# Seventeen matmuls of zeros ahead of the first product, in a gated-MLP layer with a convolutional FFN on eight cores

## The chip, the cores and the metric

The kernel runs on the eight cores of one Trainium2 chip (trn2), each core with 256 of the 2048 tokens. The time is that of the slowest core in microseconds (us); the engines are PE (TensorE matmuls), PEld (TensorE weight loads), DVE (VectorE), ACT (ScalarE), POOL (GpSimd) and SP (SyncE, which issues DMAs).

## What is computed

One layer of a decoder trunk: `x + mixer(rms_norm(x))`, then `+ conv_ffn(rms_norm(x))`, then a last RMSNorm. Cut to what matters here:

```python
def mixer_gmlp(h, w_in, b_in, v_norm_g, w_s, b_s, w_out):
    z = jax.nn.gelu(h @ w_in + b_in)          # h: 2048 x 1024, w_in: 1024 x 4096
    u, v = jnp.split(z, 2, axis=-1)
    v = rms_norm(v, v_norm_g)
    ...                                       # v mixed over chunks of 128 tokens by causal w_s, + b_s
    return (u * v) @ w_out

def conv_ffn(h, w_up, conv_w, conv_b, w_down):
    z = causal_dwconv(h @ w_up, conv_w) + conv_b
    g, v = jnp.split(z, 2, axis=-1)
    return (jax.nn.silu(g) * v) @ w_down
```

All inputs are float32, and every product is made of three matmuls: each operand is split into a high part in the reduced-precision fp32r format and the low rest, and high x high, high x low and low x high are summed in PSUM.

## The kernel before

The weights are cut into 114 panels of 128 x 1024 numbers (512 KB), and everything runs over them in order. SP loads panel p into `w_raw` (four buffers), ACT rounds it into `w_hi`, DVE subtracts to get `w_lo`, and PE multiplies with both. The program is written out by hand, engine by engine, with semaphores between the engines; each engine runs its own list in the order of the code.

The first stage computes v, the right half of `h @ w_in`, from panels 0 to 7 for two groups of 512 columns (f = 0, 1): for each k of 8 (128 input features) the 384 tokens of the core (its 256 and a chunk ahead of them, three chunks of 128) are the stationary operand and 512 columns of the panel the moving one. So each pair (k, f) takes 3 x 3 = 9 matmuls of 512 columns. The tokens `x` come in eight pieces `x[:, k, :]`, are multiplied by the gain and split into `xg` (tile operand_a), high and low. The RMS factor is applied later, so PE needs nothing but pieces of `x`, the gains and the panels to start.

To start early, panels 0 and 1 are loaded and split in two halves of 512 columns each. Function `v_first` (its matmuls are line 911) handles k = 0 and 1: 36 matmuls, 9 for each of (0, 0), (0, 1), (1, 0), (1, 1). Its waits at k = 0: for (0, 0) `xg` high (DVE, line 598), the high first half of the panel (ACT, line 364), `xg` low (DVE, line 590) and the low half (DVE, line 605); for (0, 1) the high second half (ACT, line 366, which waits for its own DMA) and its low part. From k = 2 on, `v_step` and `product` (line 807) do the work, and PE waits for whole panels (ACT line 319, DVE line 476).

What PE, DVE and ACT do before the first product: PE waits at once for `first_x_ready`. DVE fills `ones` and `minus_half` (lines 594 and 595, semaphore `constants`), then waits for the gains and x[0]. ACT starts the DMA of the gains, loads its function table and waits for `constants`.

PSUM bank 7 (`NORM_BANKS[0]`) and the tile `operand_b` are first used much later: the bank by `spread_norm` after k = 6, `operand_b` by the normalised activations after panel 8.

The tail after the last matmul squares, takes a root, scales and stores the result.

Of the kernel before, what the change touches and what calls it, by code (L numbers as in the profile page):

```python
# [15 lines left out]
P = 128  # L16
# [6 lines left out]
def program(nc, x_t, weights, scales, params, gate_bias, gate_w, v_bias, out_gain, out):  # L23
    f32 = mybir.dt.float32
# [40 lines left out]
    LAST_PANELS = 2  # L65
    HALF_COLS = COLS // 2
    Z_LAG = 2

    ctx = ExitStack()
    with ctx:  # L70
        def sb(name, shape, dt=f32):
            return ctx.enter_context(nc.sbuf_tensor(name, shape, dt))

        def sem(name):
            return ctx.enter_context(nc.semaphore(name))
# [13 lines left out]
        h_ffn = operand_a[:, :, 0:KT * WIDE].rearrange("p s (k n) -> p s k n", k=KT)  # L89

        operand_b = sb("operand_b", [P, 2, KT, WIDE], f32r)

        operand_c = sb("operand_c", [P, 2, CH * AW], f32r)
        v = operand_c[:, :, :].rearrange("p s (c f) -> p s c f", c=CH)
# [59 lines left out]
        ps = ctx.enter_context(nc.psum_tensor("ps", [P, 8, COLS], f32))  # L154
# [9 lines left out]
        SUM_BANKS, NORM_BANKS = (6, O_BANKS[6]), (7, O_BANKS[7])  # L164
# [31 lines left out]
        w_used = sem("w_used")  # L196

        constants = sem("constants")
        ident_made = sem("ident_made")
        ws_masked = sem("ws_masked")  # L200
        xg_hi_ready = sem("xg_hi_ready")
# [112 lines left out]
        def _(act):  # L314
# [57 lines left out]
            for p in range(PANELS):  # L372
# [52 lines left out]

                j = p - Z0 - Z_LAG
                if 0 <= j < UP:
# [45 lines left out]
        def _(dve):  # L473
# [111 lines left out]
            def x_lo(k):  # L585
                if k:
                    dve.wait_ge(xg_hi_ready, k)
                else:
# [2 lines left out]
                                               in1=xg[:, 0, k, :].bitcast(f32), op0=ALU.mult,  # L591
                                               op1=ALU.subtract).then_inc(xg_ready, 1)

            nc.vector.memset(ones[:, :], 1.0).then_inc(constants, 1)
            nc.vector.memset(minus_half[:, :], -0.5).then_inc(constants, 1)
            dve.wait_ge(gains_loaded, 16)
# [13 lines left out]
            for p in range(PANELS):  # L610
# [25 lines left out]

                j = p - Z0 - Z_LAG
                if 0 <= j < EARLY:
# [164 lines left out]
        def _(pe):  # L803
# [25 lines left out]
            def sum_squares(bank, squares_of, windows):  # L829
                for c, t in enumerate(windows):  # L830
                    mm = nc.tensor.matmul(ps[:, bank, c:c + 1], squares_of[:, t:t + P], ones[:, 0:1],  # L831
                                          start=True, stop=True)
                mm.then_inc(sums_done, 1)

            def spread_norm(bank):

                nc.tensor.matmul(ps[:, bank, 0:WIDE], ones[:, :], diag[:, :], start=True, stop=True).then_inc(norm_spread, 1)  # L837
# [45 lines left out]
            def v_step(p, f, k, t):  # L883
                for c in range(CH):
                    if k == 0 and f == 2:
                        pe.wait_ge(*((mean_ready, 1), (r_wide_ready, 1), (v_biased, 1))[c])
                    if k == 0 and f == 3:
                        pe.wait_ge(v_biased, c + 2)
                    mm = product(ps[:, v_bank(f, c), :], parts(xg, k, slice(c * P, (c + 1) * P)),
                                 weight_cols(p, t), k == 0, k == KT - 1)  # L890
                    if k == KT - 1 and not (f and c == CH - 1):
                        mm.then_inc(v_summed, 1)
                return mm


            def v_first(k, f):

                x_parts = [parts(xg, k, slice(c * P, (c + 1) * P)) for c in range(CH)]
                w_parts = weight_cols(k, f)
                if k:  # L900
                    pe.wait_ge(xg_hi_ready, k)
                else:
                    pe.wait_ge(first_x_ready, 1)
                pe.wait_ge((first_hi_ready, w_hi_ready)[f], k + 1)
                for n, (l, r) in enumerate(((0, 0), (1, 0), (0, 1))):
                    if n == 1:
                        pe.wait_ge(xg_ready, k + 1)
                    if n == 2:
                        pe.wait_ge((first_ready, w_ready)[f], k + 1)
                    for c in range(CH):  # L910
                        mm = nc.tensor.matmul(ps[:, v_bank(f, c), :], x_parts[c][l], w_parts[r],  # L911
                                              start=k == 0 and n == 0, stop=False)
                return mm


            for k in range(KT):
                for f in range(2):
                    if k < HALVED:
                        mm = v_first(k, f)
                        continue  # L920
                    pe.wait_ge(w_ready, k + 1)
                    pe.wait_ge(xg_ready, k + 1)
                    mm = v_step(k, f, k, f)
                mm.then_inc(w_used, 1)
                if k == SUM_AFTER:
                    pe.wait_ge(x_summed, Q)
                    sum_squares(SUM_BANKS[0], x_sq[:, 0, :], range(0, CH * P, P))
                if k == SUM_AFTER + 1:
                    pe.wait_ge(diag_ready, CH)
                    spread_norm(NORM_BANKS[0])  # L930
# [72 lines left out]
            for half in range(2):  # L1003
                for c in range(2):
# [4 lines left out]
                    for m in range(COLS // P):  # L1009
                        nc.tensor.matmul(ps[:, D_BANKS[half][c], m * P:(m + 1) * P],  # L1010
                                         x[:, half * (COLS // P) + m, (c + 1) * P:(c + 2) * P], ident[:, :],
                                         start=m == 0, stop=False, is_transpose=True)
# [88 lines left out]
```

## Time and profile before

| | us |
|---|---|
| three runs of the kernel before, median | 375.66 (375.39 to 376.02) |
| span of the profiled execution, slowest core (7) | 374.2 |
| spans of its eight cores | 372.7 to 374.2 |
| PE busy | 363.3 (97%) |
| first matmul on core 7 | 5.41 |

The span runs from the first to the last instruction of a core in one profiled execution; the time of a run has about 1.4 us around it. A timeline row gives the start of a merged group of like instructions, how long the group lasts, and its count. Matmuls are pipelined, so the pace of a group is read from the start of one group to the start of the next, divided by the count; the duration of a single one is longer than its share of the pace. Times count from the start of the span of the core in question.

### The profile page before, as it was taken

The page shows a single profiled execution, that of the slowest core. Times are in us where ns is not written, and L with a number is a line of the kernel's source. Part 1 is how long each engine was busy: PE and PEld are TensorE (multiplying, and loading weights), DVE is VectorE, ACT ScalarE, POOL GpSimd, SP SyncE. Part 2 cuts the span into 40 slices and gives each one's busy share as a digit, 9 for nine tenths or more (in the row PEclk, how much of TensorE's full clock was granted, in tenths as well). Part 3 has the DMA queues.
Part 4 walks back from the last instruction along what each step waited for, and adds up shares of the span by engine and source line. Part 5 has one row for each costly group of instructions (what it writes and reads, how often), then busy time and mean ns, then how long its engine had stood idle before and what let it go on. Part 6 is the DMA issues. An engine that isn't in the chain of part 4 may idle for free.

```text
span 374.2 us, 6332 instructions; the slowest of 8 cores (372.7 to 374.2 us)
## 1 busy us (share of the span) xinstructions
PE 363.3 (97%) x2484; PEld 337.2 (90%) x2484; DVE 266.8 (71%) x411; ACT 215.6 (58%) x349; POOL 41.3 (11%) x68
## 2 busy tenths in 40 slices
PE   4999999999999999999999999999999999999994
PEld 3888888898999999999999999999999998888882
DVE  2694459588777786655799999988888887445322
ACT  3762695888355536545486668666666655434413
POOL 1002103200223350011322000000000000000001
PEclk9999999999999999999999999999999999999999
DMA  7999333345556425556453455655555655565303
GB/s 182 321 289 287 141 115 112 112 170 163 176 167 226 146 85 175 211 176 213 153 199 126 156 193 201 220 194 202 174 171 184 202 174 173 175 204 180 116 2 112
DMA packets 19470, 65.29 MB, mean 174 GB/s; under 512 B 2288, under 2 KB 3696, under 8 KB 19312
## 3 DMA queue, kind: packets, MB, share of 16 engines
q1 hardware_dynamic: 19008, 64.34, 52.9%
q10 hardware_dynamic: 432, 0.53, 0.4%
q8 instruction: 20, 0.33, 0.4%
q14 instruction: 10, 0.08, 0.1%
HBM read 63.82 MB, written 1.05 MB: 173 GB/s over the span
## 4 chain that ended last, share of the span: by engine, by line
PE 96%; DMA 1%; issue 1%; DVE 0%; POOLq 0%; POOL 0%; DVEq 0%; SPq 0%; ACT 0%
PE ps L807 90%; PE ps L911 3%; PE ps L855 1%; DMA x<-x_t 1%; PE ps L856 1%; PE ps L1010 0%; PE ps L831 0%; PE ps L870 0%; PE ps L868 0%; PE ps L837 0%; POOLq L70 0%; POOL r_out L756 0%; DVE scratch L748 0%; PE ps L878 0%; DVE operand_a L598 0%
## 5 line engine op out<-in xcount | busy, mean ns | idle before, releaser
L476 DVE TENSOR_TENSOR w_lo<-w_raw,w_hi 128x1024 fp32r<-128x1024 f32 x112 | 138.7, 1241 | 69.7 <-ACT w_hi L319 69.4
L319 ACT ACTIVATE w_hi<-w_raw 128x1024 fp32r<-128x1024 f32 x112 | 118.0, 1057 | 96.2 <-PE ps L807 93.9
L807 PE MATMUL ps<-operand_a,w_hi 128*128 128x258 f32 x768 | 138.4, 282 | 0.0
L807 PEld LDWEIGHTS ps<-operand_a,w_hi 128*128 128x128 f32 x768 | 119.0, 189 | 0.0
L807 PE MATMUL ps<-operand_a,w_lo 128*128 128x258 f32 x384 | 108.8, 283 | 0.0
L807 PE MATMUL ps<-operand_b,w_hi 128*128 128x258 f32 x448 | 82.4, 285 | 0.0
L807 PEld LDWEIGHTS ps<-operand_a,w_lo 128*128 128x128 f32 x384 | 72.5, 189 | 0.0
L807 PEld LDWEIGHTS ps<-operand_b,w_hi 128*128 128x128 f32 x448 | 69.4, 189 | 0.3
L807 PE MATMUL ps<-operand_b,w_lo 128*128 128x258 f32 x224 | 63.3, 283 | 0.0
L807 PE MATMUL ps<-w_hi,operand_c 128*128 128x512 f32 x176 | 55.6, 395 | 0.0
L807 PE MATMUL ps<-w_hi,operand_a 128*128 128x512 f32 x168 | 53.2, 395 | 0.0
L807 PEld LDWEIGHTS ps<-operand_b,w_lo 128*128 128x128 f32 x224 | 42.3, 189 | 0.0
L807 PEld LDWEIGHTS ps<-w_hi,operand_c 128*128 128x128 f32 x176 | 33.2, 188 | 7.6
L807 PEld LDWEIGHTS ps<-w_hi,operand_a 128*128 128x128 f32 x168 | 31.9, 190 | 7.0
L807 PE MATMUL ps<-w_lo,operand_c 128*128 128x512 f32 x88 | 34.7, 394 | 0.0
L807 PE MATMUL ps<-w_lo,operand_a 128*128 128x512 f32 x84 | 33.2, 396 | 0.0
L574 DVE SCALAR_TENSOR_TENSOR scratch<-ps,par,scratch 128x256 f32<-128x256 f32 x64 | 30.9, 482 | 1.1
L807 PEld LDWEIGHTS ps<-w_lo,operand_c 128*128 128x128 f32 x88 | 16.6, 188 | 3.8
L762 POOL TENSOR_TENSOR normed<-x,r_wide 128x258 f32<-128x258 f32 x16 | 14.2, 894 | 47.6 <-DVE operand_b L510 26.5
L756 POOL TENSOR_TENSOR r_out<-mean_out,minus_half 128x1 f32<-128x1 f32 x2 | 1.1, 550 | 162.9 <-DVE mean_out L742 162.9
L807 PEld LDWEIGHTS ps<-w_lo,operand_a 128*128 128x128 f32 x84 | 15.8, 188 | 3.6
L437 ACT ACTIVATE scratch<-ps,par 128x256 f32<-128x256 f32 x32 | 17.5, 547 | 0.0
(100 smaller groups left out, 301.3 us busy)
## 6 DMA issues: line engine op xcount, KB each, us to landing
w_raw<-weights SPq DMA_DIRECT2D x112, 512.0 KB, 4.3
x<-x_t SPq DMA_DIRECT2D x8, 192.0 KB, 7.8
w_raw<-weights SPq DMA_DIRECT2D x4, 256.0 KB, 6.4
row<-v_bias SPq DMA_DIRECT2D x1, 1024.0 KB, 9.9
b_s<-gate_bias SPq DMA_DIRECT2D x1, 516.0 KB, 12.1
row<-out_gain SPq DMA_DIRECT2D x1, 512.0 KB, 6.8
out<-scratch ACTq DMA_DIRECT2D x2, 256.0 KB, 2.6
ws<-gate_w SPq DMA_DIRECT2D x1, 256.0 KB, 9.5
```

The lines of the kernel that those rows point to most:

```text
L319: nc.scalar.activation(w_hi[:, p % SPLIT, :], w_raw[:, p % RAW, :], ACT.Copy).then_inc(w_hi_ready, 1)
L437: nc.scalar.activation(conv[:, i % 2, h, :], src, ACT.Identity, scale=conv_w[:, HALO, j:j + 1], bias=conv_b[:, j:j + 1]).then_inc(conv_beg ...
L476: nc.vector.tensor_tensor(w_lo[:, p % SPLIT, :], w_raw[:, p % RAW, :], w_hi[:, p % SPLIT, :].bitcast(f32), ALU.subtract).then_inc(w_ready, 1)
L574: nc.vector.scalar_tensor_tensor(out=into, in0=src[:, tap:tap + TOKENS], scalar=conv_w[:, tap, j:j + 1], in1=into, op0=ALU.mult, op1=ALU.a ...
L756: nc.gpsimd.tensor_tensor(dst, src, minus_half[:, 0:src.shape[-1]], ALU.pow).then_inc(root_ready, 1)
L762: nc.gpsimd.tensor_tensor(normed[:, nth % 2, :], wide_x[:, nth % KT, :], r_wide[:, which, :], ALU.mult).then_inc(normed_ready, 1)
L807: mm = nc.tensor.matmul(out_ap, left[l], right[r], start=first and n == 0, stop=last and n == 2)
L855: nc.tensor.matmul(ps[:, mix_bank(i), at:at + 2 * P], v_hi, ws_own[:, c - 1, g], start=True, stop=False)
L856: mm = nc.tensor.matmul(ps[:, mix_bank(i), at:at + P], v_lo, ws_own[:, c - 1, g, 0, :], start=False, stop=True)
L911: mm = nc.tensor.matmul(ps[:, v_bank(f, c), :], x_parts[c][l], w_parts[r], start=k == 0 and n == 0, stop=False)
```

## The change

DVE first fills 256 columns of `operand_b` with zeros. PE waits for that and then runs seventeen matmuls with these zeros as both operands (the stationary one is their first 128 columns), 256 columns each, into bank 7, which nobody reads before it is overwritten. Then the first product follows with the waits that it had. Nothing else is changed or moved.

```diff
+    WARM_UPS, WARM_COLS = 17, HALF_COLS
...
         operand_b = sb("operand_b", [P, 2, KT, WIDE], f32r)
+        zeros = operand_b[:, 0, 0, 0:WARM_COLS]
...
+        zeros_made = sem("zeros_made")
...
+            nc.vector.memset(zeros.bitcast(f32), 0.0).then_inc(zeros_made, 1)
             nc.vector.memset(ones[:, :], 1.0).then_inc(constants, 1)
             nc.vector.memset(minus_half[:, :], -0.5).then_inc(constants, 1)
...
+            pe.wait_ge(zeros_made, 1)
+            for _ in range(WARM_UPS):
+                nc.tensor.matmul(ps[:, NORM_BANKS[0], 0:WARM_COLS], zeros[:, 0:P], zeros, start=True, stop=True)
+
             for k in range(KT):
                 for f in range(2):
                     if k < HALVED:
```

`HALF_COLS` is 256 and `P` is 128.

## Rows read from the trace of the kernel before

**Rows 1.** The page's head and its busy times by engine:

```profile
span 374.2 us, 6332 instructions; the slowest of 8 cores (372.7 to 374.2 us)
PE 363.3 (97%) x2484; PEld 337.2 (90%) x2484; DVE 266.8 (71%) x411; ACT 215.6 (58%) x349; POOL 41.3 (11%) x68
```

**Rows 2.** Waits of PE; then pieces of the chain that ended last (start, us):

```profile
PE ps L911 <- DVE operand_a L598: 5.4, 1, 5.4
...
1.23 3.59 DMA x<-x_t
...
5.41 11.03 PE ps L911 x36
16.44 16.65 PE ps L807 x72
...
96.27 2.94 PE ps L807 x24
```

**Rows 3.** Timeline of core 7, PE alone, first products (start, us, count):

```profile
5.41 2.93 PE L911 MATMUL ps<-w_hi,operand_a 128*128 128x512 f32 x6 [5.41 <-DVE operand_a L598]
8.14 1.48 PE L911 MATMUL ps<-w_lo,operand_a 128*128 128x512 f32 x3
9.42 2.14 PE L911 MATMUL ps<-w_hi,operand_a 128*128 128x512 f32 x6
11.40 0.85 PE L911 MATMUL ps<-w_lo,operand_a 128*128 128x512 f32 x3
12.09 1.57 PE L911 MATMUL ps<-w_hi,operand_a 128*128 128x512 f32 x6
...
16.28 0.39 PE L807 MATMUL ps<-w_hi,operand_a 128*128 128x512 f32 x1
```

**Rows 4.** The same timeline of core 3:

```profile
5.10 2.93 PE L911 MATMUL ps<-w_hi,operand_a 128*128 128x512 f32 x6 [5.10 <-DVE operand_a L598]
7.82 1.16 PE L911 MATMUL ps<-w_lo,operand_a 128*128 128x512 f32 x3
8.82 1.57 PE L911 MATMUL ps<-w_hi,operand_a 128*128 128x512 f32 x6
```

**Rows 5.** The same timeline of core 5:

```profile
9.12 2.56 PE L911 MATMUL ps<-w_hi,operand_a 128*128 128x512 f32 x6
11.52 0.87 PE L911 MATMUL ps<-w_lo,operand_a 128*128 128x512 f32 x3
...
16.41 0.40 PE L807 MATMUL ps<-w_hi,operand_a 128*128 128x512 f32 x1
```

**Rows 6.** Weight loads of line 911, core 7 (duration ns min/median/max):

```profile
L911 PEld LDWEIGHTS ps<-w_hi,operand_a x24: 187/192/333, 5.4 to 15.1; 128*128 128x128 f32 x24
```

**Rows 7.** Timeline of core 7, DVE and ACT, to the first products' operands:

```profile
0.90 0.17 DVE L594 MEMSET ones<- 128x128 f32 x1 [0.90 <-PEq L1094]
1.02 0.06 DVE L595 MEMSET minus_half<- 128x3 f32 x1
1.25 1.28 ACT L355 ACT_TABLE_LOAD   x1 [1.25 <-PEq L1094]
4.93 0.42 DVE L598 TENSOR_SCALAR operand_a<-x,par 128x384 fp32r<-128x384 f32 x1 [3.86 <-DMA x<-x_t]
7.99 0.63 ACT L366 ACTIVATE w_hi<-w_raw 128x512 fp32r<-128x512 f32 x1 [3.15 <-DMA w_raw<-weights]
13.31 1.23 DVE L476 TENSOR_TENSOR w_lo<-w_raw,w_hi 128x1024 fp32r<-128x1024 f32 x1 [1.15 <-ACT w_hi L319]
15.49 1.23 DVE L476 TENSOR_TENSOR w_lo<-w_raw,w_hi 128x1024 fp32r<-128x1024 f32 x1 [0.43 <-ACT w_hi L319]
```

**Rows 8.** Timelines of core 6 (two rows) and core 1 (two rows):

```profile
7.86 0.63 ACT L366 ACTIVATE w_hi<-w_raw 128x512 fp32r<-128x512 f32 x1 [3.53 <-DMA w_raw<-weights]
15.81 0.39 PE L807 MATMUL ps<-w_hi,operand_a 128*128 128x512 f32 x1
...
7.73 0.63 ACT L366 ACTIVATE w_hi<-w_raw 128x512 fp32r<-128x512 f32 x1 [3.39 <-DMA w_raw<-weights]
16.13 0.39 PE L807 MATMUL ps<-w_hi,operand_a 128*128 128x512 f32 x1
```

**Rows 9.** Spans and mean granted clocks of three cores:

```profile
core 1: 374.1 us, clock 0.998
...
core 6: 374.0 us, clock 0.996
core 7: 374.2 us, clock 0.998
```

**Rows 10.** Busy time by stretch, core 7 (PE, PEld, DVE, ACT, POOL, then PEclk):

```profile
5.00:8.00 3.00, 2.59 (x6) 2.11 (x7) 1.57 (x3) 0.01 (x1) 0.00 (x0) 1.00 0.85 202
369.00:372.00 3.00, 0.00 (x0) 0.00 (x0) 1.04 (x3) 1.12 (x3) 0.55 (x1) 1.00 0.59 221
372.00:374.20 2.20, 0.00 (x0) 0.00 (x0) 0.00 (x0) 0.00 (x0) 0.00 (x0) 0.62 0.53 176
```

## The prediction

> **What bounds the kernel now.** I read the page's head first, then the waits of PE and the chain that ended last, then the timeline of the first 20 us core by core. PE is busy for 363.3 of 374.2 us [rows 1]. It has one wait worth listing: 5.4 us for the first piece of x, a DMA of 3.59 us and the DVE step behind it; from 5.41 us the chain is PE without a break [rows 2]. So whatever makes the first products finish sooner moves the end by as much, as long as the operands behind them are there.
>
> The timeline shows that the first products are slow [rows 3]. The three matmuls from 8.14 to 9.42 us take 1.28 / 3 = 0.427 us each: 512 columns at 1.2 GHz, the lower of the clock's two levels. The 72 of the chain from 16.44 us take 16.65 / 72 = 0.231 us each [rows 2], which is the upper level and a little more. The clock column reads 1.00 for 5 to 8 us all the same [rows 10], so the start is read by the pace. When does the clock rise? On core 7 the six from 9.42 to 11.40 take 1.98 us = 0.427 n + 0.231 (6 - n), so n = 3, and the rise is at 10.7 us, 5.3 us after the first matmul [rows 3]. The same sum on core 3: 1.00 us for three, n = 1.6, rise at 8.5, that is 3.4 us after the start [rows 4]. On core 5: 2.40 us for six, n = 5.2, rise at 11.3, the latest of all [rows 5]. So it takes sustained matmuls, and the delay differs from core to core. Core 7 pays 12 x (0.427 - 0.231) = 2.35 us, and 0.16 us more for its first matmul.
>
> **The fill of zeros.** DVE filled 128 columns in 0.17 us and 3 in 0.06 [rows 7], so 256 cost 0.06 + 256 x 0.11 / 125 = 0.29 us, from 0.90 to 1.19. Behind it stand the fills of `ones` and `minus_half`, now done at about 1.37 instead of 1.08 us. ACT waits for both, but its table load runs to 2.53 us and hides it; DVE then idles until 4.93 us. Cost on the path: nothing. PE starts about 0.04 us after the zeros, at 1.23 us.
>
> **The seventeen matmuls.** No row has 256 columns at the lower clock. The nearest is 0.427 us for 512 columns, which scales to 0.213. Upper bound: at the upper clock 258 columns take 2.94 / 24 = 0.1225 us [rows 2] where 258 / 2.4 is 0.1075; adding that 0.015 us gives 0.228. Seventeen take 3.62 to 3.88 us, with 0.16 for the first 3.8 to 4.05: they end at 5.0 to 5.3 us. I take 5.1, by the 512-column row, where nothing was left over beside the columns. x[0] is ready at 4.93 + 0.42 = 5.35 us on core 7, so the first product isn't delayed there, and PE idles 0.1 to 0.4 us between the two.
>
> A rule speaks against that count. The Trainium skill (TensorE: Matmul & The Clock Gate, Part 3, "The mechanism") says that a weight load overlaps a matmul in flight only when their row groups differ, and its section on LDWEIGHTS gives 107 ns for 128 columns. All loads here take the whole array, so each warm-up would be an estimated 0.32 us, all of them 5.4, and the first product would start at 6.7 instead of 5.4 us. The trace disagrees for 512 columns: 0.427 us leaves no room for a load [rows 3].
>
> **What an early rise gives.** If these matmuls count as work, the rise comes 3.4 to about 6.2 us after 1.23, at 4.6 to 7.4 us. On core 7, with the latest of these, the first nine products run 5.41, 6.00, then 0.427 each to 7.4 and 0.231 after: done by 8.4 us instead of 9.42. Here the gain meets the next wait. The product (0, 1) needs the second half of panel 0, whose high part ACT ends at 7.99 + 0.63 = 8.62, set by its DMA [rows 7]. PE starts it at 8.67 even if the clock had been high from the start; 27 matmuls x 0.231 = 6.24 us later, at 14.91, it is at k = 2. The low part of panel 2 is ready at 13.31 + 1.23 = 14.54, in time; that of panel 3 at 16.72, where PE would want it at 14.91 + 18 x 0.231 = 19.07 [rows 7]. Later panels have more slack, since ACT and DVE there wait on buffers that PE frees. So core 7 gains 16.28 - 14.91 = 1.37 us, of the 2.35 that the clock costs. The idle 0.3 to 1.1 us before 8.67 doesn't bring the clock down again, if the end of the kernel is a guide: PE did nothing from 369 to 372 us at a granted 1.00, and only after 372 does it show 0.62 [rows 10].
>
> The slowest core counts. Core 6: its half is ready at 7.86 + 0.63 = 8.49, k = 2 at 8.54 + 6.24 = 14.78 instead of 15.81, a gain of 1.03 [rows 8] and a span of 373.0. Core 1: 14.65 instead of 16.13 [rows 8], 374.1 - 1.48 = 372.6. Core 7: 374.2 - 1.37 = 372.8 [rows 9]. The others start below 374 and have the same kind of gain. The slowest is then core 6 at 373.0, 1.2 us less than 374.2. Around the span lie 375.66 - 374.2 = 1.4 us: **374.4 us**. With the DMAs of an execution 0.5 us either way it is 373.9 to 374.9.
>
> **Rivals.** *First: the clock rises when it did before.* Two things could do that: zeros, or moving both operands from the same place, may not count as work; or the idle stretch between the last warm-up and the first product may void what was done. The latter is worst on the cores whose x lands last, which are the slowest ones. No row shows a short idle stretch ahead of a rise. Then nothing is gained or lost: 375.7 us. The skill's section on PE-mode transpose in the same page says that transposes don't count as PE busy in the way that matmuls do; it lends this rival some weight, as it shows that not every instruction on PE wakes the clock, and no run here shows it yet.
>
> *Second: a gain on some cores only.* If one slow core of the eight keeps its late rise, the time is that core's. Core 6 without gain and the others with theirs is 374.0; with one late core drawn anew each run, 374.9 to 375.6 us measured.
>
> *Third, on the other side: the warm-ups outlast the operands and wake nothing.* The longest weight load took 333 ns [rows 6], in the slow stretch. If a 256-column matmul can't hide it, seventeen take 5.7 us and the first product starts at 6.9. With the rise at 10.7 on core 7, 3.64 / 0.427 = 8.5 matmuls are slow and 27.5 x 0.231 = 6.35 us follow: k = 2 at 17.05, 0.77 us late. Core 5, with its rise at 11.3, comes to 17.33, 0.92 late on a lower span [rows 5]. The slowest is core 7 at 375.0, measured 376.4 us. It decides from a warm-up of (5.41 - 1.23) / 17 = 0.246 us on, and only if the clock isn't woken; with an early rise the same delay costs core 7 just 6.9 + 36 x 0.231 = 15.2 instead of 14.91, and the gain stays at 0.9 to 1.1 us.
>
> **Chances and range.** Early rise on all slow cores, 374.4: 0.55 (0.05 of it with the loads not hidden, 0.2 us above that). No earlier rise, 375.7: 0.30. Some cores only, 375.2: 0.10. Slower, 376.4: 0.05. A measurement of this kernel tells about 0.2%, 0.75 us, from no change. Of the first case nearly all is faster; of the second 0.28 is the same and 0.02 slower; of the third 0.03 is faster and 0.07 the same. That makes 0.57 faster, 0.36 the same, 0.07 slower. The range takes in the first three cases, 373.9 to 375.9 us; the slower one is left out.
>
> **What would show it.** In the changed profile PE starts at about 1.2 us with seventeen matmuls at 0.21 to 0.23 us each. If I am right, the first three groups of products have a pace near 0.231 us by 8 us, the second product of nine is released by ACT's line for the second half, with a gap of about a microsecond before it, and k = 2 starts near 14.9 us on core 7. If the first rival holds, the pace stays at 0.427 until 8.5 to 11.3 us. If the third holds, the first product starts after 6 us. I am wrong above all if the few tenths between the warm-ups and the product matter.

## The result and the profile after

| 21 executions each | before | after |
|---|---|---|
| median, us | 375.9 | 375.3 |
| ratio to before | | 0.9984 (0.9977 to 0.9991) |
| span of the slowest core, median of executions | | 373.6 |
| first profiled execution: slowest core | 374.2 (core 7) | 374.0 (core 6) |
| the same execution: mean of the eight cores | 373.6 | 372.8 |

The change makes the kernel faster by 0.16%, 0.6 us, where 1.2 to 1.3 us was forecast. In some executions the granted clock of some cores stands at 0.81 from about 10 to 175 us and the time is over 390 us (6 of 21 with the change and 1 of 21 before; whether the change makes this likelier is open), so all comparisons leave these executions out, and of a kernel that had no other only the first 10 us and the spans of the cores at the full clock are used.

The page of the kernel after, its head, busy times and the slices of PE:

```profile
span 374.0 us, 6367 instructions; the slowest of 8 cores (372.3 to 374.0 us)
...
PE 365.0 (98%) x2501; PEld 338.4 (90%) x2501; DVE 267.6 (72%) x412; ACT 215.5 (58%) x349; POOL 42.4 (11%) x68
...
PE   7999999999999999999999999999999999999994
```

It answers to [rows 1]: seventeen matmuls more, the first slice a 7 and no longer a 4, and PE busy 1.7 us longer in a span that is 0.2 us shorter (another core is the slowest). The PE timeline of core 7 after, against [rows 3]:

```profile
1.25 4.00 PE L922 MATMUL ps<-operand_b 128*128 128x256 f32 x17 [1.25 <-DVE operand_b L597]
5.05 2.11 PE L915 MATMUL ps<-w_hi,operand_a 128*128 128x512 f32 x6
7.00 0.86 PE L915 MATMUL ps<-w_lo,operand_a 128*128 128x512 f32 x3
7.70 1.56 PE L915 MATMUL ps<-w_hi,operand_a 128*128 128x512 f32 x6
9.10 0.85 PE L915 MATMUL ps<-w_lo,operand_a 128*128 128x512 f32 x3
...
14.51 0.50 PE L811 MATMUL ps<-w_hi,operand_a 128*128 128x512 f32 x1 [0.38 <-DVE w_lo L479]
```

The warm-ups start at 1.25 us, and the product follows at 5.05. The first six products take 1.95 us = 0.427 n + 0.231 (6 - n), n = 2.9, so the clock rises at about 6.2 us, not at 10.7. From 7.00 us on all goes at 0.23 us a matmul. The first 36 products end early enough for k = 2 to start at 13.96, but it starts at 14.51: the bracket names DVE's low part of panel 2 (line 479, the old 476). Such a wait stood nowhere in [rows 3].

The slowest core, 6, shows it at its worst. Its PE timeline, then its DVE and ACT:

```profile
5.24 1.64 PE L915 MATMUL ps<-w_hi,operand_a 128*128 128x512 f32 x6 [0.35 <-ACT w_hi L367]
6.72 0.85 PE L915 MATMUL ps<-w_lo,operand_a 128*128 128x512 f32 x3
8.37 1.63 PE L915 MATMUL ps<-w_hi,operand_a 128*128 128x512 f32 x6 [0.80 <-ACT w_hi L369]
...
15.67 0.49 PE L811 MATMUL ps<-w_hi,operand_a 128*128 128x512 f32 x1 [0.83 <-DVE w_lo L479]
```

```profile
0.93 0.27 DVE L597 MEMSET operand_b<- 128x256 f32 x1 [0.93 <-PEq L1102]
14.39 1.23 DVE L479 TENSOR_TENSOR w_lo<-w_raw,w_hi 128x1024 fp32r<-128x1024 f32 x1 [2.19 <-ACT w_hi L322]
...
13.30 1.06 ACT L322 ACTIVATE w_hi<-w_raw 128x1024 fp32r<-128x1024 f32 x1 [1.75 <-DMA w_raw<-weights]
...
34.51 1.06 ACT L322 ACTIVATE w_hi<-w_raw 128x1024 fp32r<-128x1024 f32 x1 [3.34 <-DMA w_raw<-weights]
```

Here the clock was high before the first product (six in 1.48 us), and PE then stood still twice: 1.0 us for the second half of panel 0 (ready at 8.23) and 1.0 us for panel 2, whose DMA landed at 13.3 and whose low part was ready at 15.62. k = 2 starts at 15.67, only 0.14 us earlier than in [rows 8]. The waits of this core in its first 60 us (total, times, longest) hold one more that is new:

```profile
PE ps L922 <- DVE operand_b L597: 1.3, 1, 1.3
...
PE ps L811 <- DVE w_lo L479: 0.8, 1, 0.8
PE ps L915 <- ACT w_hi L369: 0.8, 1, 0.8
PE ps L841 <- DVE diag L488: 0.4, 1, 0.4
```

The last is the spreading of the norm after k = 6, for which DVE is late because it splits a panel that landed late: ACT's step at 34.51 us, ahead of DVE's, waited for its DMA. This core starts that spreading at 37.79 us, where it did at 37.30 before, so nothing of its gain is left, and its span is 374.0 us as it was. Over the eight cores, k = 2 started at 15.07 to 16.41 us before (mean 15.74) and starts at 14.51 to 15.67 after (mean 14.85). On seven of eight it starts 0.05 us behind the low part of panel 2; on core 2 it waited 1.9 us for the second half of panel 0 instead.

### The profile page after: what moved, and what is told of

Read it like the earlier page. It is cut to its first block, busy times and chain, and to the rows that moved or that the text cites. A ratio compares the mean times of both kernels' runs of the same rounds, so it can differ in the third digit from the quotient of the medians.

```text
span 374.0 us, 6367 instructions; the slowest of 8 cores (372.3 to 374.0 us)
## 1 busy us (share of the span) xinstructions
PE 365.0 (98%) x2501; PEld 338.4 (90%) x2501; DVE 267.6 (72%) x412; ACT 215.5 (58%) x349; POOL 42.4 (11%) x68
## 4 chain that ended last, share of the span: by engine, by line
PE 88%; DMA 7%; DVE 2%; issue 1%; ACT 1%; SPq 0%; POOLq 0%; POOL 0%; DVEq 0%
PE ps L811 84%; DMA w_raw<-weights 7%; PE ps L859 1%; DVE w_lo L479 1%; ACT w_hi L322 1%; PE ps L860 1%; PE ps L1018 0%; PE ps L841 0%; DVE diag L488 0%; PE ps L874 0%; PE ps L872 0%; DVE scratch L585 0%; DVE w_lo L609 0%; ACT w_hi L369 0%; POOLq L71 0%
## 5 line engine op out<-in xcount | busy, mean ns | idle before, releaser
L766 POOL TENSOR_TENSOR normed<-x,r_wide 128x258 f32<-128x258 f32 x16 | 15.3, 961 | 45.2 <-DVE operand_b L513 25.9
```

Of the source, the lines that this page charges most:

```text
L766: nc.gpsimd.tensor_tensor(normed[:, nth % 2, :], wide_x[:, nth % KT, :], r_wide[:, which, :], ALU.mult).then_inc(normed_ready, 1)
```

## The experiments

Theory A: the gain is the earlier rise of the clock, and it takes matmuls that go on nearly up to the rise. A rise is read from the pace, as in the prediction. Theory A2 adds that what the clock gives back is cut off at k = 2 by the landing of panel 2 and, less often, of the second half of panel 0.

### Eight warm-ups

```diff
-    WARM_UPS, WARM_COLS = 17, HALF_COLS
+    WARM_UPS, WARM_COLS = 8, HALF_COLS
```

> Eight warm-ups instead of seventeen: they run from 1.25 to 3.1 us, and TensorE then idles for about 2.3 us until the first product. Theory A (the clock rises only after matmuls that go on, nearly unbroken, up to the rise; the gain of the change is that earlier rise): on most cores the pace of the products stays at 0.43 us until 8.5 to 11.3 us, as in the kernel before, and the time is that of before, 375.7 to 376.0 us. Rival B (any early matmuls shorten the wait for the clock, by about their own length): the rise comes some 1.8 us earlier than before, at 6.7 to 9.5 us, and half of the gain or more stays, 375.5 us or less. Rival C (the gain has nothing to do with the clock, but with an engine's or a queue's start): the gain stays whole, ratio 0.9984.

The PE timeline of core 5:

```profile
1.26 2.08 PE L922 MATMUL ps<-operand_b 128*128 128x256 f32 x8 [1.26 <-DVE operand_b L597]
5.16 2.90 PE L915 MATMUL ps<-w_hi,operand_a 128*128 128x512 f32 x6 [1.82 <-DVE operand_a L602]
7.86 1.48 PE L915 MATMUL ps<-w_lo,operand_a 128*128 128x512 f32 x3
9.14 2.56 PE L915 MATMUL ps<-w_hi,operand_a 128*128 128x512 f32 x6
11.54 0.85 PE L915 MATMUL ps<-w_lo,operand_a 128*128 128x512 f32 x3
```

The rise is at 11.3 us, as in [rows 5] to the tenth. Over the eight cores it comes 3.0 to 6.2 us after the first product, as before. In time from the start of the span that is 7.6 to 11.3 us, 8.9 in the mean, against 9.8 and 9.3 in the two profiled executions of before. The core spans are 373.4 us in the mean (18 of them) against 373.4 before on the same chip (30). So the eight early matmuls gave no gain that these spans show, and B, which asked for 1.8 us, and C fall. That they bring the rise forward by a few tenths isn't excluded.

### Thirteen warm-ups

The same line with 13.

> Thirteen warm-ups, which end at about 4.2 us and leave TensorE idle for 0.6 to 1.6 us ahead of the first product. Theory A with the idle stretch as its limit (with 0.2 to 1.2 us idle the rise came at 4.3 to 7.3 us on nearly all cores, with 2 us on none): some cores, those whose x[0] lands late, rise only at 8 to 11.5 us, and the span of the slowest is near that of before, 374 us. Rival (any stretch up to 2 us is tolerated): all eight rise by 7.5 us, and the spans are those of the changed kernel, a mean of 373.0 us.

The PE timeline of core 7 (three rows), then that of core 5 (three rows):

```profile
1.25 3.14 PE L922 MATMUL ps<-operand_b 128*128 128x256 f32 x13 [1.25 <-DVE operand_b L597]
5.22 2.93 PE L915 MATMUL ps<-w_hi,operand_a 128*128 128x512 f32 x6 [0.83 <-DVE operand_a L602]
7.95 1.48 PE L915 MATMUL ps<-w_lo,operand_a 128*128 128x512 f32 x3
...
1.25 3.14 PE L922 MATMUL ps<-operand_b 128*128 128x256 f32 x13 [1.25 <-DVE operand_b L597]
4.91 1.66 PE L915 MATMUL ps<-w_hi,operand_a 128*128 128x512 f32 x6 [0.51 <-DVE operand_a L602]
6.41 0.86 PE L915 MATMUL ps<-w_lo,operand_a 128*128 128x512 f32 x3
```

These are two cores of one execution, both idle for under a microsecond: the first six products of one take 2.73 us, those of the other 1.50. Three cores rise early (4.3 to 5.1 us), four late (8.9 to 9.7), one at 7.5. The first rival of the prediction was thus a real mechanism, one that seventeen warm-ups keep rare. The core spans are 373.2 us in the mean (20) against 373.5 before on the same chip (62), half of the changed kernel's gain. The expectation asked for late rises where x[0] lands late. The four late cores are those with the longest idle stretches, 0.75 to 0.83 us against 0.41 to 0.73, but the margin is 0.02 us, and with seventeen warm-ups three cores rose early with 0.78 to 0.93 us of idle. So the length of the stretch alone doesn't decide.

### Twenty-six warm-ups

The same line with 26.

> Twenty-six warm-ups. Theory A with the cap of the operands: nine more warm-ups at 0.21 us, or 0.12 once the clock is up, end at 5.9 to 6.9 us, so the first product starts up to 1.4 us later than in the changed kernel. Nine products then take 2.1 us and end at 8.0 to 9.0 us, while the second half of panel 0 is there at 7.5 to 8.7 us on most cores, and panel 2 at 14.5 us or later: k = 2 starts within 0.3 us of the changed kernel, and the time is the same as its 375.3 to 375.5 us. Rival (the first product's start sets the end): the time is later by what the start is, 376.0 us or more.

The PE timeline of core 0:

```profile
1.25 5.29 PE L922 MATMUL ps<-operand_b 128*128 128x256 f32 x26 [1.25 <-DVE operand_b L597]
6.38 1.57 PE L915 MATMUL ps<-w_hi,operand_a 128*128 128x512 f32 x6
7.79 0.85 PE L915 MATMUL ps<-w_lo,operand_a 128*128 128x512 f32 x3
8.48 1.54 PE L915 MATMUL ps<-w_hi,operand_a 128*128 128x512 f32 x6
```

All eight cores rise at 4.1 to 6.6 us. The first product starts at 6.3 us in the mean, 1.0 us later than in the changed kernel, and the second nine at 8.4, where they start at 8.0. The ten core spans are 373.0 us in the mean against 373.4 before on the same chip, a gain of 0.4 us; the changed kernel gained 0.6 on another chip. So most of the delay is hidden, as the theory says, but ten spans can't tell whether a few tenths are lost, and there is no time to set beside the rival's 376.0 us.

### Lightened panels, without and with warm-ups

Only the first 512 columns of panels 0 to 3 are loaded, the rest is a constant, so part of the product is not the reference's.

```diff
-                    sp.dma_start(w_raw[:, p, COLS:PANEL], halves[1]).then_inc(w_loaded[p], 16)
...
+                if p < RAW:
+                    sp.dma_start(w_raw[:, p, 0:COLS], weights[p][:, 0:COLS]).then_inc(w_loaded[p], 16)
...
+            for p in range(RAW):
+                nc.gpsimd.memset(w_raw[:, p, COLS:PANEL], 0.5).then_inc(filled, 1)
```

> The kernel before, without warm-ups, with only the first 512 columns of each of panels 0 to 3 loaded; GpSimd fills the other half with a constant, so part of the products is of a made-up weight. This leaves out 1 MB of the first transfers. Theory A (TensorE alone, at the lower clock, sets the first 16 us of before): nothing is waited for that wasn't before, and the time is that of before within 0.3 us, 375.6 to 376.0 us; perhaps x[0] lands 0.1 to 0.3 us earlier. Rival (before is held by the transfers too): over 0.5 us faster.

> The changed kernel with the same lightened panels 0 to 3, half of each a constant fill. Theory A (what the earlier clock gives is cut off by the landing of the second half of panel 0 and of panel 2): with these waits gone, TensorE runs from its first product to k = 2 at 0.231 us a matmul, 36 x 0.231 = 8.3 us, so k = 2 starts at 13.5 to 14.1 us, and the time is 2.0 to 2.4 us under that of the lightened kernel without warm-ups, about 373.5 us, where the change gave 0.6. Rival (the change gave 0.6 us because the clock rises late or partly): the two lightened kernels differ by 0.6 us as well.

Measured: 375.68 us without warm-ups, 373.96 us with them (six executions each, on one chip). Core spans: 373.3 and 371.7 us in the mean of 48. The kernel before has 373.4 on this chip (30), so the first is as slow as it, and the clock is worth 1.7 us when the transfers are out of the way, against 0.6 us with them. The forecast of 2.0 to 2.4 us was a little high. The PE timeline of core 7, lightened and with warm-ups:

```profile
4.99 1.66 PE L922 MATMUL ps<-w_hi,operand_a 128*128 128x512 f32 x6
6.48 0.85 PE L922 MATMUL ps<-w_lo,operand_a 128*128 128x512 f32 x3
7.17 1.56 PE L922 MATMUL ps<-w_hi,operand_a 128*128 128x512 f32 x6
...
13.47 0.39 PE L818 MATMUL ps<-w_hi,operand_a 128*128 128x512 f32 x1
```

No wait from the first product to k = 2 at 13.47: 36 matmuls in 8.48 us. Core 5 of the same execution shows what an idle stretch can cost:

```profile
1.25 3.99 PE L929 MATMUL ps<-operand_b 128*128 128x256 f32 x17 [1.25 <-DVE operand_b L602]
6.02 2.93 PE L922 MATMUL ps<-w_hi,operand_a 128*128 128x512 f32 x6 [0.78 <-DVE operand_a L607]
8.75 1.19 PE L922 MATMUL ps<-w_lo,operand_a 128*128 128x512 f32 x3
```

Its x[0] landed late, PE idled 0.8 us, and the clock rose at 9.5 us only. Its first product is 1.0 us later than that of core 7, and its 36 take 10.0 us. Its span is 373.5 us, and the execution took 375.26 us, where the other five took 373.8 to 374.2.

### Panel 2 in two halves

```diff
-    HALVED = 2
+    HALVED = 3
...
-    for p in range(2):
+    for p in range(3):
         weights[p] = weights[p].reshape(P, 2, 512).transpose(1, 0, 2).reshape(P, PANEL)
```

> The changed kernel, with panel 2 loaded and split in two halves as panels 0 and 1 are. Theory A2 (in the changed kernel k = 2 starts 0.05 us after the low part of the whole panel 2 on seven of eight cores, and that wait cuts the gain off): the first half is ready over 1 us earlier, the waits of 0.3 to 1.0 us before k = 2 go, k = 2 starts 0.3 to 0.6 us earlier on the mean core, and the time falls by 0.3 to 0.6 us under the changed kernel's, to about 374.9 us. What is late next is the second half of panel 0. Rival (panel 2 doesn't decide, or its first half lands no earlier): the time of the changed kernel within 0.2 us.

The PE timeline of core 0, up to k = 2 (last row):

```profile
4.76 1.66 PE L915 MATMUL ps<-w_hi,operand_a 128*128 128x512 f32 x6
6.26 0.86 PE L915 MATMUL ps<-w_lo,operand_a 128*128 128x512 f32 x3
7.93 1.65 PE L915 MATMUL ps<-w_hi,operand_a 128*128 128x512 f32 x6 [0.82 <-ACT w_hi L369]
...
14.25 1.32 PE L915 MATMUL ps<-w_hi,operand_a 128*128 128x512 f32 x5
```

The wait before k = 2 is gone on all eight cores; k = 2 starts at 14.04 to 14.86 (mean 14.35, against 14.85), and the wait that is left is the second half of panel 0, on four cores, and 0.4 us ahead of panel 1 on a fifth. The core spans are 372.6 us in the mean (78), 0.4 under the changed kernel's on the same chip. So panel 2 did hold the mean core. The time doesn't settle it: 0.9978 (0.9963 to 0.9993) of before overlaps the changed kernel's 0.9985 below, with executions from 374.4 to 376.35 us. In the three of 375.96 us and more some cores have spans of 374.0 to 374.6, and what made them late was not traced.

### The changed kernel on the same chip

> The changed kernel once more, so that its traces and times stand on the same chip as the others here: 375.3 us, 0.4 to 0.7 us under the kernel before; the rise of the clock at 4.2 to 7.4 us on every core whose first product starts within about 0.9 us of the last warm-up.

0.9985 (0.9975 to 0.9995) of before; core spans 373.03 us in the mean (86) against 373.67 before (172). All eight rises come at 4.6 to 7.2 us. The wait before k = 2 is there on three of the four cores whose clock was full until then, 0.1 to 0.8 us.

### The kernel before, a second profile

> The kernel before once more, for a second profiled execution of it: is the landing of panel 2 in the first one typical? Theory A2 says that the low part of panel 2 is ready at 14.0 to 15.6 us in every kernel here, whatever TensorE does, and that before hides the late ones behind its slow products, so k = 2 starts at 15.1 to 16.5 us with no wait ahead of it on nearly all cores. Rival (the warm-ups make the transfers or DVE late): the low part of panel 2 is ready by 14.9 us on all eight cores here, as in the first execution, against up to 15.6 us with warm-ups.

The low part of panel 2 is ready at 13.9 to 14.95 us (mean 14.56; 14.0 to 14.9, mean 14.43, in the first), and one core of eight waits for it, 0.06 us. That is within 0.05 us of what the rival asked for. With seventeen warm-ups the two executions had means of 14.79 and 14.80, with late ones up to 15.6. But 15.3, 15.4 and 15.95 came with eight warm-ups as well, where the clock rose as before, and the means of the runs with eight, thirteen and twenty-six warm-ups are 14.75, 14.36 and 14.50. They follow no order in the number of warm-ups, so the rival isn't borne out, but the 0.3 us between 16 cores of before and 16 of the changed kernel stay open. The slow products of before start k = 2 late enough to hide nearly all such landings.

### The second half of panel 0 from ScalarE's queue

```diff
             act.dma_start(par[:, 0:2 * KT], scales).then_inc(gains_loaded, 16)
+            second = weights[0].rearrange("q n -> (q n)").rearrange("(h q n) -> h q n", h=2, q=P)[1]
+            act.dma_start(w_raw[:, 0, COLS:PANEL], second).then_inc(w_loaded[0], 16)
```

> The changed kernel, with the second half of panel 0 issued by ScalarE's queue right behind the gains (at about 1.3 us), not by SyncE's at 1.7 us. Theory A2: where the second half of panel 0 is the wait (two of eight cores, 1.0 and 1.9 us), it lands up to 1 us earlier, and those cores gain; x[0] may land a little later, since it shares the transfers. Time within 0.3 us of the changed kernel either way, since panel 2 holds most cores. Rival (one more queue slows the others, x[0] lands so late that the stretch between warm-ups and product grows over 1 us and the clock rises late): slower, back to 375.9 us or more.

Measured is 1.004 (1.0025 to 1.0055) of before, 377.8 us: the rival. The PE timeline of core 0, and its busy time by stretch (PE, PEld, DVE, ACT, POOL, then PEclk):

```profile
1.26 4.00 PE L925 MATMUL ps<-operand_b 128*128 128x256 f32 x17 [1.26 <-DVE operand_b L600]
7.92 2.07 PE L918 MATMUL ps<-w_hi,operand_a 128*128 128x512 f32 x6 [2.66 <-DVE operand_a L605]
9.78 1.49 PE L918 MATMUL ps<-w_lo,operand_a 128*128 128x512 f32 x3
```

```profile
5.00:9.00 4.00, 1.34 (x7) 0.87 (x6) 1.53 (x3) 1.43 (x4) 0.00 (x0) 1.00 0.94 225
9.00:12.00 3.00, 3.00 (x9) 2.35 (x8) 2.61 (x6) 2.37 (x5) 0.00 (x0) 0.50 1.06 324
```

x[0] lands at 5.0 to 7.3 us, 1.8 us later in the mean than in the changed kernel, so the first product starts at 5.6 to 7.9 us. The moved half lands at 6.9 us in the mean, no earlier than the 6.6 of the changed kernel. The edit also lets SP issue all that comes behind x[0] about 0.45 us earlier, and which of the two delays x[0] wasn't separated. After 2.66 us idle the clock, which had risen, is granted at 0.50 again, at a moment when the product already runs. Three cores lose it so, two others rise only at 10.6 and 10.7, and one idle for 1.7 us keeps it.

### Transposes for warm-ups

```diff
-            pe.wait_ge(zeros_made, 1)
-            for _ in range(WARM_UPS):
-                nc.tensor.matmul(ps[:, NORM_BANKS[0], 0:WARM_COLS], zeros[:, 0:P], zeros, start=True, stop=True)
+            pe.wait_ge(ident_made, 2)
+            for _ in range(15):
+                nc.tensor.matmul(ps[:, NORM_BANKS[0], 0:P], ident[:, :], ident[:, :], start=True, stop=True,
+                                 is_transpose=True)
```

> Instead of the matmuls of zeros, fifteen transposes of the 128 x 128 identity in float32 (in the kernel they take 0.108 us each at the upper clock, so 0.216 at the lower), from about 1.9 to 5.2 us. If transposes count for the clock as matmuls do, it rises at 5 to 8 us as in the changed kernel. If they don't, the rise comes 3.0 to 6.2 us after the first product, at 8 to 11.5 us, and the time is that of before.

The PE timeline of core 0:

```profile
1.86 3.42 PE L921 MATMUL ps<-ident 128*128 128x128 f32 x15 [1.86 <-POOL ident L771]
5.76 1.66 PE L914 MATMUL ps<-w_hi,operand_a 128*128 128x512 f32 x6 [0.47 <-DVE operand_a L601]
```

The first six products take 1.50 us: the clock is high. All eight cores rise at 4.9 to 7.3 us. The one time is 375.24 us, and the core spans are 373.2 us in the mean (14) against 373.7 before on the same chip (172). Float32 transposes of the identity wake the clock as the matmuls of zeros do.

### Both: panel 2 in halves and twenty-two warm-ups

`HALVED = 3` and `WARM_UPS = 22`.

> Panel 2 in two halves, as in the run with three halved panels, and twenty-two warm-ups instead of seventeen, which end at 5.2 to 6.1 us and so close the idle stretch on the cores whose x[0] lands last. Theory A2: the waits before k = 2 are gone, no core rises late, and the spans that reached 374 us or more with seventeen warm-ups and three halved panels are gone too: 374.4 to 374.9 us measured, a core mean near 372.6 us. Rival (the late cores there came from something else, such as late halves of panel 0): core spans of 374 us and more stay in some executions, with 375.3 us or more as the median.

> Three halved panels and twenty-two warm-ups once more, the likely best version, for a timing where the first one gave none. Theory A2: core spans of 372.2 to 373.4 us with none of 374 us or more, so 374.7 to 375.0 us measured, about 1.1 us (0.3%) under the kernel before and 0.5 us under the changed one. Rival (late cores have another cause than the idle stretch): some executions with a core at 374 us or more, and a median of 375.3 us or more.

The PE timeline of core 0 in the second one, up to k = 2 (last row):

```profile
1.25 4.76 PE L922 MATMUL ps<-operand_b 128*128 128x256 f32 x22 [1.25 <-DVE operand_b L597]
5.86 1.56 PE L915 MATMUL ps<-w_hi,operand_a 128*128 128x512 f32 x6
...
14.34 1.32 PE L915 MATMUL ps<-w_hi,operand_a 128*128 128x512 f32 x5
```

The first one gave core spans alone: 372.8 us in the mean (12) against 373.5 before on the same chip (62). The second one: 372.5 us (74) against 373.35 before (132) on its chip, 0.8 us less. All rises come at 4.4 to 7.3 us in the two profiles. But the second has only three times, 374.5, 374.9 and 376.1 us, with a ratio of 0.9987 (0.9970 to 1.0005), and the last had one core at 374.4. The mean core is faster than before. That the time is, or that this kernel beats the changed one, isn't settled, nor is the cause of that late core.

## Why the prediction held, and which step was off

- **What bounds the kernel**: right. PE's first products at the lower clock, with the chain unbroken behind them.
- **The fill**: 0.27 us measured for 0.29, warm-ups from 1.25 us for 1.23, nothing lost elsewhere.
- **The seventeen matmuls**: 3.8 us to the next start, where 3.8 to 4.05 was worked out, and 5.05 us against 5.1. The nearest row, 0.427 us for 512 columns, scaled well. On three cores x[0] was ready 0.2 to 0.3 us before the first product, and waited for the warm-ups. By the Trainium skill's rule on weight loads (TensorE: Matmul & The Clock Gate, Part 3, "The mechanism") the warm-ups would have taken an estimated 5.4 us. The same section also says that a load into the background weight buffer is pulled ahead of matmuls in flight, and with that the 3.8 us agree.
- **The rise**: right in kind, and forecast a few tenths too late. It came at 4.3 to 6.9 us where 4.6 to 7.4 was forecast, 3.0 to 5.6 us after the first warm-up where the range taken from before was 3.4 to 6.2.
- **The cap at the second half of panel 0**: expected on cores 1, 6 and 7, found on core 6 (1.0 us), core 2 (1.9 us) and slightly on core 4. On core 7 the half was ready before PE asked for it, so the expected gap of about a microsecond isn't there.
- **The term that was mis-sized** is the wait for panel 2, which the sum put at nothing: "The low part of panel 2 is ready at 13.31 + 1.23 = 14.54, in time". It compared one core's landing in one execution with a start worked out to 14.91. Measured, that wait set k = 2 on seven of eight cores, where PE alone would have been 0.3 to 1.0 us earlier. The lightened pair (1.7 against 0.6 us) and the halved panel 2 (0.4 us more on the mean core) show what the transfers take. On the mean core this wait stood in for the one that was forecast: k = 2 at 14.85 us, with 14.65 to 14.91 worked out. On core 6 it made the whole miss: 15.67 us for 14.78.
- **The slowest core**: "a span of 373.0" for core 6 put the landings of one execution into a maximum over eight. The slowest core after has a median span of 373.6, with 373.0 for the mean core. On one chip 10 of 86 core spans are still at 373.9 us or more, where 60 of 172 were before. That late panels or a late x make these too is likely from the one traced case, and not shown. Around a span lie 1.7 us, and not 1.4: 375.68 for 374.0 in the profiled execution, while the prediction took a span and a median of different executions. The 0.6 us of the slowest core and the 0.3 us around it are the whole distance from the forecast.
- **Later slack**: not so on the slowest core. Up to the norm's spreading ACT waited there for landings and never for buffers, and a 0.4 us wait for the diagonal is new.
- **Rivals**: the first (no earlier rise) occurs core by core with thirteen warm-ups. With seventeen it took one core of the lightened kernel, idle for 0.8 us, while three cores of the changed kernel, idle for 0.8 to 0.9 us, rose early. The argument from transposes falls, since they wake the clock here. The second (one late core drawn anew) fits the time, 374.9 to 375.6 us, but not the profile: all eight cores rose early, and the late one was held by its panel. The third did not happen, as the loads are hidden.

The forecast of 374.4 us lay 0.9 us under the 375.3 measured. The 373.9 to 374.9 us given for the case that came true missed it; the stated range held it only because it took in the rivals as well. So the direction and the mechanism of the gain were right, the size was half, and that the range held was in part luck.

## What to carry to other kernels

When a lower clock ends earlier, the work behind it runs into whatever the slow stretch used to hide. So the gain of a warm-up isn't the slow matmuls' extra time but at most the slack of the next operands, and on eight cores the slack of the latest one. Read the landing of each operand on every core, and take the worst of eight, not the core that is slowest today. Let the warm-ups last until about the landing of the first operand: eight gave nothing here, thirteen half of the gain, and nine more than seventeen cost the mean core at most a few tenths.

## What was not expected of the hardware

- An idle stretch of 0.4 to 0.8 us between thirteen warm-ups and the product cost four of eight cores their early rise and left three others theirs, in one execution.
- The granted clock fell back after 2.7 us without a matmul, when the products had already begun, and stayed at 0.50 from 9 to 12 us.
- Fifteen float32 transposes raise the clock, at 4.9 to 7.3 us. The Trainium skill (TensorE: Matmul & The Clock Gate, Part 4, "PE-mode transpose") says that transposes don't count as PE busy in the same way, beside a measurement in bf16, and here all eight cores disagree.
- With a DMA moved to a second queue, issued 0.45 us earlier there, x[0] on the other queue landed 1.8 us later in the mean, and up to 3 us later on a core.
